# Indirect transfers of an expert stage: skipping empty places, asking three blocks ahead, and a new order for the first weight chunks

## Chip, cores and metric

One core of one Trainium2 chip runs the whole kernel. The metric is the device time of one execution in microseconds (us); a time quoted for a kernel is the median of its runs. A trace comes from one profiled execution.

## The reference, cut to what matters

A decoder block over 2048 tokens of 1024 features: a hybrid mixer (gated linear attention and differential attention), a memory cross-attention, a mixture of experts, a final RMSNorm. The change touches the experts. Each token picks the best of 4 groups and the best 2 of the 4 experts in it, so there are 4096 assignments over 16 experts. The assignments of an expert are padded to whole blocks of 128 rows:

```python
padded = ((counts + MOE_BLOCK - 1) // MOE_BLOCK) * MOE_BLOCK
dest = pad_start[e_s] + (jnp.arange(a_) - start[e_s])
xs = jnp.zeros((n_rows, h.shape[1]), h.dtype).at[dest].set(h[tok_s])
...
hid = jax.nn.silu(xb @ w_g[e]) * (xb @ w_u[e])          # one block of 128 rows, one expert
return hid @ w_d[e]
...
contrib = ys[dest] * gate_s[:, None].astype(ys.dtype)
return jax.ops.segment_sum(contrib, tok_s, num_segments=t_)
```

Counted from the reference's own inputs, the 16 experts get 209 to 328 assignments each, which makes 39 blocks in use. The last of them (block 38, counted from 0) holds 43 assignments and 85 empty places.

## The kernel before

The stages run one after another: front, mid, diff, out, cross, route, expert. Only the last two matter here.

**Route stage** (`route_phase`). VectorE works out, from the router's logits, which token sits at which place of which block, and leaves five tables in SBUF: `rows` (the token whose features a place reads, 0 for an empty place), `outs` (the row of `x3` that a place adds to; for an empty place a spare row behind the 2048 real ones), `weight` (the gate), `table` (expert of each block, whether it changed, the count of blocks). SyncE meanwhile loads expert 0's weights into `raw`. GpSimd (POOL) only fills a few constants at the start.

**Expert stage** (`expert_phase`). Every engine walks through the same `NBLK` = 47 steps, the most blocks that padding can give. Blocks 39 to 46 are wholly empty in this run; for them the matrix products are branched over, but the other instructions still run. For block b:

- POOL gathers 128 rows of `h4` (4 KB each) into `xg[b % 2]` with one indirect transfer (L2220), copies the gate column (L2229), and later scatters the block's result, added to `x3`, with a second indirect transfer (L2239). A scatter waits until the one before it has landed, because two experts may add to the same row.
- TensorE (PE) transposes the gathered rows (L2378), multiplies by gate and up weights (48 matmuls, L2383 to L2385), transposes the hidden block (L2404) and multiplies by the down weights (24 matmuls).
- ScalarE (ACT) and VectorE (DVE) split each f32 operand into a high and a low part: rows (L2268, L2321), weights of a new expert in chunks of 1024 columns (L2278, L2330), hidden block (L2295, L2355). ACT also does the SiLU (L2287). Both scale the result by the gate into `y` (L2303, L2339).

The order on POOL's queue is: gathers of blocks 0 and 1, and then for each b: gather b + 2, gate column b, scatter b - 1. A result may be written to `y[b % 2]` only once the scatter two blocks earlier has landed; POOL says so with `y_free` (L2235), which it raises inside `scatter` after that wait. In the step of block 0, ACT and DVE first split the first block's rows and then the eight weight chunks.

When 39 scatters have landed, SyncE loads the 16 row tiles of `x3` (L2208). ACT, once it is through all 47 steps, squares and sums each tile (L2310); POOL makes the scales of four tiles at a time (L2255, L2257), DVE multiplies (L2365), SyncE stores (L2211).

Of the kernel before, what the change touches and what calls it, by code (L numbers as in the profile page):

```python
# [33 lines left out]
SEQ = 2048  # L34
# [10 lines left out]
NBLK = (2 * SEQ + EXPERTS * (P - 1)) // P  # L45
# [1823 lines left out]
LAST = TOTAL + 1  # L1869


def route_phase(nc, c, b_rg, b_re, logits, rows, outs, weight, table, preload):

# [5 lines left out]
    with ExitStack() as ctx:  # L1879
# [25 lines left out]
        gate = sb("gate", [P, NT, 2])  # L1905
        val, pad, spare = sb("val", [P, NBLK]), sb("pad", [P, NBLK]), sb("spare", [P, 1])
        cps, rps = ps("cps", [P, 2, NT * EXPERTS]), ps("rps", [P, 2, NBLK])
        bias_in, set_ok, ask_exp, exp_ok, count_ok, count_mm, hot_ok, hot_used, rows_mm, step_dve, step_pool = (
            sem(n) for n in ("bias_in", "set_ok", "ask_exp", "exp_ok", "count_ok", "count_mm", "hot_ok", "hot_used",
                             "rows_mm", "step_dve", "step_pool"))  # L1910
        with nc.Block() as block:
            @block.sync
            def _(sp):
# [4 lines left out]
            @block.gpsimd  # L1918
            def _(pool):
                o = Order(pool, step_pool)  # L1920
                real = dict(allow_small_or_imprecise_dtypes=True)
                o(pool.iota(rank[:], [[-1, PER_GROUP]], base=PER_GROUP, channel_multiplier=0, **real))
                o(pool.iota(thr[:], [[P, NT]], base=0, channel_multiplier=0, **real))
                o(pool.iota(blk_id[:], [[1, NBLK]], base=0, channel_multiplier=0, **real))
                o(pool.iota(row_id[:], [[1, P]], base=0, channel_multiplier=0, **real))
                o(pool.iota(token[:], [[P, NT]], base=1, channel_multiplier=1, **real))
                o(pool.iota(spare[:], [[0, 1]], base=SEQ + 1, channel_multiplier=1, **real))
                o(pool.memset(keep[:], 1.0))
                o(pool.memset(keep[:, :, 0:1], 0.0))
                o(pool.memset(one[:], 1.0))  # L1930

                o(pool.affine_select(out=before[:], in_=one[:], compare_op=ALU.is_gt, fill=0.0, base=0,
                                     pattern=[[1, P]], channel_multiplier=-1))
                pool.sem_inc(set_ok, 1)

            @block.scalar
            def _(act):
# [20 lines left out]
            def _(dve):  # L1958
# [116 lines left out]
                dve.wait_ge(hot_used, 2 * NT // ROUND)  # L2075
                o(dve.tensor_copy(val[:], rps[:, 0, :]))
                dve.tensor_copy(weight[:], rps[:, 1, :])
                dve.tensor_scalar(rows[:], val[:], -1.0, 0.0, ALU.add, ALU.max)
                o(dve.tensor_scalar(pad[:], val[:], 0.0, spare[:, 0:1], ALU.is_equal, ALU.mult))
                dve.scalar_tensor_tensor(out=outs[:], in0=val[:], scalar=-1.0, in1=pad[:], op0=ALU.add, op1=ALU.add)  # L2080


GU_COLS = 2 * DE
# [13 lines left out]
                 w_down[bass.ds(e, 1), :, :].rearrange("a (k p) n -> p (a k) n", p=P)).then_inc(done, 16)  # L2097


def expert_phase(nc, c, h4, w_gate, w_up, w_down, rows, outs, weight, table, x3, raw, first_in, gain, out):  # L2100

# [9 lines left out]
    GU, DN = GU_COLS, D  # L2111
    DOWN = KC * GU
    ALL = DOWN + ND * DN
    with ExitStack() as ctx:
        sb, ps, sem = alloc(nc, ctx, "exp")
        wh, wl = sb("wh", [P, ALL], F32R), sb("wl", [P, ALL], F32R)
        xg = [sb(f"xg{u}", [P, D]) for u in range(2)]
        xT = sb("xT", [P, 2, KC, P], F32R)
        sg, hid = sb("sg", [P, DE]), sb("hid", [P, DE])
        hT = sb("hT", [P, 2, ND, P], F32R)  # L2120
# [7 lines left out]
        gu_dma, dn_dma, gu_raw, dn_raw, pool_go, y_out, passed, gate_ok = (sem(n) for n in (  # L2128
            "gu_dma", "dn_dma", "gu_raw", "dn_raw", "pool_go", "y_out", "passed", "gate_ok"))
        y_free = sem("y_free")  # L2130
        x_in = [sem(f"x_in{u}") for u in range(2)]
        RAW_TILES = RAW_COLS // D
        more = sb("more", [P, NT - RAW_TILES, D])
        gb, sq = sb("gb", [P, D]), sb("sq", [P, 2, D], BF16)
# [25 lines left out]
        with nc.Block() as block:  # L2160
# [53 lines left out]
            @block.gpsimd  # L2214
            def _(pool):
                def gather(b):

                    pool.wait_ge(s["x_turned"], upto(b - 2))
                    pool.sem_inc(pool_go, 1)
                    pool.indirect_dma_start(out=xg[b % 2][:], out_offset=None, in_=h4[:, :],  # L2220
                                            in_offset=bass.IndirectOffsetOnAxis(ap=rows[:, b:b + 1], axis=0)
                                            ).then_inc(x_in[b % 2], 16)

                def gates(b):

                    pool.wait_ge(s["y_low"], upto(b - 2))
                    pool.wait_ge(s["y_high"], upto(b - 2))
                    pool.sem_inc(pool_go, 1)
                    pool.tensor_copy(gcol[b % 2][:], weight[:, b:b + 1]).then_inc(gate_ok, 1)  # L2229

                def scatter(b):

                    if b:
                        pool.wait_ge(y_out, 16 * b)
                    pool.sem_inc(y_free, 1)  # L2235
                    pool.wait_ge(s["y_low"], upto(b))
                    pool.wait_ge(s["y_high"], upto(b))
                    pool.sem_inc(pool_go, 1)
                    pool.indirect_dma_start(out=x3[:, :], out_offset=bass.IndirectOffsetOnAxis(ap=outs[:, b:b + 1], axis=0),  # L2239
                                            in_=y[b % 2][:], in_offset=None, compute_op=ALU.add).then_inc(y_out, 16)  # L2240

                pool.sem_inc(y_free, 1)
                gather(0)
                gather(1)
                for b in range(NBLK):
                    if b + 2 < NBLK:
                        gather(b + 2)
                    gates(b)
                    if b:
                        scatter(b - 1)  # L2250
                scatter(NBLK - 1)
                for q in range(NT // 4):
                    four = slice(4 * q, 4 * q + 4)
                    pool.wait_ge(ss_ok, 4 * q + 4)
                    pool.tensor_tensor(ms[:, four], ss[:, four], c.eps[:], ALU.add).then_inc(ms_ok, 1)  # L2255
                    pool.wait_ge(ms_ok, q + 1)
                    pool.tensor_tensor(rs[:, four], ms[:, four], c.half[:], ALU.pow).then_inc(rs_ok, 1)  # L2257
                pool.wait_ge(y_out, 16 * NBLK)

            @block.scalar  # L2260
            def _(act):
# [3 lines left out]
                def rows_high(b):  # L2265
                    act.wait_ge(s["x_turned"], upto(b))
                    for half in range(2):
                        act.activation(xT[:, 0, 4 * half:4 * half + 4, :].rearrange("p k n -> p (k n)"), xps[:, half, :],  # L2268
                                       ACT.Copy).then_inc(s["x_hi"], 1)
# [11 lines left out]

                def step(b, u, pair, first, last):
                    if first:
                        rows_high(0)
                        round_weights(0, gu_raw, "gu_hi", "gu_ok", 0, KC, GU)
                    act.wait_ge(s["gu_mm"], upto(b))
                    act.activation(sg[:], gups[:, 0, :], ACT.Silu).then_inc(s["silu_ok"], 1)  # L2287
                    if not last:
                        rows_high(b + 1)
                        round_weights(b + 1, gu_raw, "gu_hi", "gu_ok", 0, KC, GU)  # L2290
                    if not first:
                        result(b - 1, 1 - u)
                    round_weights(b, dn_raw, "dn_hi", "dn_ok", DOWN, ND, DN)
                    act.wait_ge(s["h_turned"], upto(b))
                    act.activation(hT[:, 0, :, :].rearrange("p k n -> p (k n)"), hps[:], ACT.Copy).then_inc(s["hT_hi"], 1)  # L2295
                    if last:
                        result(b, u)
# [15 lines left out]
            def _(dve):  # L2313
# [26 lines left out]

                def step(b, u, pair, first, last):
                    if first:
                        rows_low(0)
                        rest_of_weights(0, "gu_ok", "gu_hi", 0, KC, GU)
                    dve.wait_ge(s["silu_ok"], upto(b))
                    dve.wait_ge(s["h_turned"], upto(b - 1))
                    dve.tensor_tensor(hid[:], sg[:], gups[:, 1, :], ALU.mult).then_inc(s["hid_ok"], 1)
# [95 lines left out]
def trunk(nc, x, mem, norm_mix_g, w_in, w_gla_a2, b_gla_a, gla_norm_g, diff_norm_g, lambda_q1, lambda_k1,  # L2443
# [12 lines left out]
    with ExitStack() as ctx:  # L2456
# [32 lines left out]
        with ExitStack() as cross:  # L2489
            logits = cross.enter_context(nc.sbuf_tensor("logits", [P, NT, GROUPS + EXPERTS], F32))  # L2490
            with ExitStack() as fold:
# [1 line left out]
                out_phase(nc, c, x, mixed, w_out[0], x2, wqk, wqk_d)  # L2493
                cross_phase(nc, c, x2, wqk, wvo_d, w_router_grp[0], w_router_exp[0],
                            norm_ffn_g[0], x3, h4, logits)
            rows = cross.enter_context(nc.sbuf_tensor("rows", [P, NBLK], I32))
            outs = cross.enter_context(nc.sbuf_tensor("outs", [P, NBLK], I32))
            weight = cross.enter_context(nc.sbuf_tensor("weight", [P, NBLK], F32))
            table = cross.enter_context(nc.sbuf_tensor("table", [P, LAST + 1], I32))
            with ExitStack() as expert:  # L2500
                raw = expert.enter_context(nc.sbuf_tensor("raw", [P, RAW_COLS], F32))
                first_in = sem("first_in")

                def load_first(sp):
                    load_gate_up(sp, raw, w_e_gate[0], w_e_up[0], 0, first_in)
                    load_down(sp, raw, w_e_down[0], 0, first_in)

                route_phase(nc, c, b_router_grp[0], b_router_exp[0], logits, rows, outs, weight, table, load_first)
                expert_phase(nc, c, h4, w_e_gate[0], w_e_up[0], w_e_down[0], rows, outs, weight, table, x3, raw, first_in,
                             norm_final_g, out)  # L2510


# [22 lines left out]
```

## Time and profile before

| what | value |
|---|---|
| median of 3 runs (lowest, highest) | 2758.62 us (2757.85, 2764.22) |
| the profiled execution's own time | 2760.01 us |
| its span in the trace | 2758.3 us |
| PE busy, share of the span | 2478.5 us, 90% |
| DVE, ACT, POOL busy | 1210.9, 969.0, 386.9 us |
| expert stage in the trace | about 1950 us to the end |
| DMA of the whole span | 412.08 MB, 149 GB/s |

Times in rows are us from the start of the span. The profiled execution took 1.4 us more than the median, and 1.7 us of its own time lie outside the span. A busy share is a mean over stages, so each stage has to be read by itself.

### The profile page before, as it was taken

Reading aid. Unit: us, or ns where it says so; the run is one execution under the profiler, and the core shown is the slowest. Engines: PE = TensorE matmul, PEld = TensorE weight load, DVE = VectorE, ACT = ScalarE, POOL = GpSimd, SP = SyncE. Lnnn points to the kernel's source line nnn. Section 1 sums busy time; section 2 is a strip of 40 time slices with the busy share of each in tenths; the row PEclk is TensorE's granted clock in tenths of the full one; section 3 lists DMA queues with packets and bytes.
Section 4 is the critical chain, followed back from the end, with each engine's and each line's share of the span. In section 5 each row is a group of like instructions: output and inputs, shape, how many; then the busy total and the mean of one; then the engine's idle time right before and its main releaser. Section 6 shows DMA issues by size and latency. Waiting matters only on the chain. (4 is left out here: it accounts for less than half of the span.)

```text
span 2758.3 us, 39964 instructions
## 1 busy us (share of the span) xinstructions
PE 2478.5 (90%) x14176; PEld 2084.4 (76%) x14176; DVE 1210.9 (44%) x2172; ACT 969.0 (35%) x1801; POOL 386.9 (14%) x602
## 2 busy tenths in 40 slices
PE   7999889999699989979978999994799999999961
PEld 6888778888588867658866888884688888888851
DVE  4222243333466667752212333334454555455434
ACT  4332221111465667651001222220244444344323
POOL 1000001111323232220000000000011111111223
PEclk9999989999899999989988999996799999999985
DMA  5433245443624241436433222123366775657557
GB/s 196 161 134 119 81 166 178 149 157 134 216 69 127 69 154 62 148 129 233 171 124 145 76 77 91 61 84 130 130 194 202 243 240 160 211 167 241 153 156 239
DMA packets 202278, 412.08 MB, mean 149 GB/s; under 512 B 18448, under 2 KB 96560, under 8 KB 200240
## 3 DMA queue, kind: packets, MB, share of 16 engines
q1 hardware_dynamic: 163568, 345.49, 35.4%
q0 software_dynamic: 13536, 49.29, 7.3%
q10 hardware_dynamic: 25056, 15.73, 1.9%
q8 instruction: 74, 1.21, 0.2%
q14 instruction: 44, 0.36, 0.0%
HBM read 276.77 MB, written 133.69 MB: 149 GB/s over the span
## 5 line engine op out<-in xcount | busy, mean ns | idle before, releaser
L2383 PE MATMUL exp_gups<-exp_wh,exp_xT 128*128 128x512 f32 x624 | 247.9, 397 | 4.7 <-DVE exp_wl L2330 3.5
L2385 PE MATMUL exp_gups<-exp_wh,exp_xT 128*128 128x512 f32 x624 | 244.3, 391 | 0.0
L2384 PE MATMUL exp_gups<-exp_wl,exp_xT 128*128 128x512 f32 x624 | 243.9, 391 | 0.0
L2330 DVE TENSOR_TENSOR exp_wl<-raw,exp_wh 128x1024 fp32r<-128x1024 f32 x192 | 220.9, 1220 | 19.6 <-ACT exp_wh L2278 19.0
L858 PE MATMUL mid_job<-hts,mid_w 128*128 128x256 f32 x1536 | 189.8, 282 | 17.8 <-POOLq L649 10.0
L858 PEld LDWEIGHTS mid_job<-hts,mid_w 128*128 128x128 f32 x1536 | 183.5, 190 | 20.4 <-POOLq L649 10.2
L1602 PE MATMUL cross_sc<-wqk,cross_hT 128*128 128x512 f32 x768 | 186.4, 402 | 2.0 <-DVE cross_hT L1771 2.0
L445 PE MATMUL front_job<-front_w,hts 128*128 128x512 f32 x768 | 185.4, 400 | 1.4 <-DVE hts L355 1.4
L2278 ACT ACTIVATE exp_wh<-raw 128x1024 fp32r<-128x1024 f32 x192 | 185.5, 1054 | 1.4 <-issue 0.4
L1602 PE MATMUL cross_acc<-cross_wvo,cross_pT 128*128 128x512 f32 x768 | 179.5, 393 | 0.0
L1602 PEld LDWEIGHTS cross_sc<-wqk,cross_hT 128*128 128x128 f32 x768 | 146.5, 193 | 35.7 <-DVE cross_hT L1771 2.4
L445 PEld LDWEIGHTS front_job<-front_w,hts 128*128 128x128 f32 x768 | 144.6, 190 | 34.9 <-DVE hts L355 1.8
L1602 PE MATMUL out_acc<-out_w,out_oT 128*128 128x512 f32 x720 | 167.0, 391 | 0.0
L1602 PEld LDWEIGHTS cross_acc<-cross_wvo,cross_pT 128*128 128x128 f32 x768 | 143.5, 189 | 29.6
L2239 POOL DMA_INDIRECT x<-exp_y,outs x47 | 75.2, 1599 | 604.2 <-DVE exp_y L2339 546.4
L1196 ACT ACTIVATE diff_pr<-diff_pr,diff_nmx 128x128 f32<-128x128 f32 (+15 forms) x128 | 152.6, 1192 | 17.7 <-DVE diff_nmx L1304 16.8
L1602 PEld LDWEIGHTS out_acc<-out_w,out_oT 128*128 128x128 f32 x720 | 134.1, 188 | 27.2
L1412 PE MATMUL diff_ops<-diff_v,diff_aT 128*128 128x128 f32 x1088 | 148.8, 277 | 0.4 <-ACT diff_o_sb L1211 0.4
L2383 PEld LDWEIGHTS exp_gups<-exp_wh,exp_xT 128*128 128x128 f32 x624 | 117.7, 189 | 28.8 <-DVE exp_wl L2330 3.9
L2385 PEld LDWEIGHTS exp_gups<-exp_wh,exp_xT 128*128 128x128 f32 x624 | 117.7, 189 | 25.5
L1412 PEld LDWEIGHTS diff_ops<-diff_v,diff_aT 128*128 128x128 f32 x1088 | 136.0, 194 | 0.7 <-issue 0.6
L2384 PEld LDWEIGHTS exp_gups<-exp_wl,exp_xT 128*128 128x128 f32 x624 | 117.9, 189 | 23.7
(311 smaller groups left out, 4316.6 us busy)
## 6 DMA issues: line engine op xcount, KB each, us to landing
raw<-in_w_e_gate SPq DMA_DIRECT2D x16, 2048.0 KB, 13.3
raw<-in_w_e_up SPq DMA_DIRECT2D x16, 2048.0 KB, 18.1
raw<-in_w_e_down SPq DMA_DIRECT2D x16, 2048.0 KB, 8.6
hl<-hts SPq DMA_DIRECT2D x8, 2048.0 KB, 10.5
hts<-hl SPq DMA_DIRECT2D x7, 2048.0 KB, 10.6
front_xin<-in_x SPq DMA_DIRECT2D x16, 512.0 KB, 5.6
hi_d<-mid_qk_hi SPq DMA_DIRECT2D x32, 256.0 KB, 3.5
lo_d<-mid_qk_lo SPq DMA_DIRECT2D x32, 256.0 KB, 3.9
```

What stands on the lines that cost most here:

```text
L445: last = pe.matmul(job[:, j % 4, :], hts[t // 2 % 2][:, a, k, (t % 2) * P:(t % 2 + 1) * P], w[:, b, k, col:col + 512], start=(k == 0 and a ...
L858: last = pe.matmul(job[:, (6 * n + h + h // 2) % 3, m * GT:(m + 1) * GT], w[:, a, k, cols], buffer(n)[:, b, k, :], start=(k == 0 and a == ...
L1196: act.activation(pr[w][m][:, 0:(i + 1) * P], pr[w][m][:, 0:(i + 1) * P], ACT.Exp, scale=-1.0, bias=nmx[w][:, m, chunks(i) - 1:chunks(i)], ...
L1412: last = pe.matmul(ops[:, n % 2, 0:DV], aT[:, g % 4, b, :], v[n // NT % 2][:, t, :], start=(t == 0), stop=(t == i))
L1602: last = pe.matmul(dst, left[:, a, k, :], right[:, b, k, cols], start=(n == 0), stop=(n == len(passes) - 1))
L2239: pool.indirect_dma_start(out=x3[:, :], out_offset=bass.IndirectOffsetOnAxis(ap=outs[:, b:b + 1], axis=0), in_=y[b % 2][:], in_offset=None ...
L2278: act.activation(wh[:, cols], raw[:, cols], ACT.Copy).then_inc(s[name], 1)
L2330: dve.tensor_tensor(wl[:, cols], raw[:, cols], wh[:, cols].bitcast(F32), ALU.subtract).then_inc(s[name], 1)
L2383: pe.matmul(dst, left[:, 0, k, :], wh[:, cols], start=first, stop=False)
L2384: pe.matmul(dst, left[:, 0, k, :], wl[:, cols], start=False, stop=False)
L2385: return pe.matmul(dst, left[:, 1, k, :], wh[:, cols], start=False, stop=last)
```

## The change

Both indirect transfers use the table `outs`, in which an empty place names a row past the last token, and both get a bound (`bounds_check=SEQ - 1, oob_is_err=False`) by which such a place is skipped; `rows` is gone. The two buffers `xg` are made before the route stage, cleared by POOL in it, and their first two gathers are issued at its end, as soon as `outs` is written. In the expert stage POOL gathers block 2 first and then, for each b, block b + 3. For block 0, ACT rounds three weight chunks before it touches the rows (`AHEAD = 3`), DVE likewise.

```diff
+def gather_rows(pool, h4, outs, xg, b, done):
+    pool.indirect_dma_start(out=xg[b % 2][:], out_offset=None, in_=h4[:, :],
+                            in_offset=bass.IndirectOffsetOnAxis(ap=outs[:, b:b + 1], axis=0),
+                            bounds_check=SEQ - 1, oob_is_err=False).then_inc(done, 16)
...
                 pool.sem_inc(set_ok, 1)
+                for u in range(2):
+                    pool.memset(xg[u][:], 0.0).then_inc(xg_clear, 1)
+                pool.wait_ge(xg_clear, 2)
+                pool.wait_ge(outs_ok, 1)
+                pool.sem_inc(asked, 1)
+                for b in range(2):
+                    gather_rows(pool, h4, outs, xg, b, rows_in[b])
...
-                dve.tensor_scalar(rows[:], val[:], -1.0, 0.0, ALU.add, ALU.max)
                 o(dve.tensor_scalar(pad[:], val[:], 0.0, spare[:, 0:1], ALU.is_equal, ALU.mult))
-                dve.scalar_tensor_tensor(out=outs[:], in0=val[:], scalar=-1.0, in1=pad[:], op0=ALU.add, op1=ALU.add)
+                dve.scalar_tensor_tensor(out=outs[:], in0=val[:], scalar=-1.0, in1=pad[:], op0=ALU.add, op1=ALU.add).then_inc(outs_ok, 1)
...
                     pool.wait_ge(s["x_turned"], upto(b - 2))
                     pool.sem_inc(pool_go, 1)
-                    pool.indirect_dma_start(out=xg[b % 2][:], out_offset=None, in_=h4[:, :],
-                                            in_offset=bass.IndirectOffsetOnAxis(ap=rows[:, b:b + 1], axis=0)
-                                            ).then_inc(x_in[b % 2], 16)
+                    gather_rows(pool, h4, outs, xg, b, x_in[b % 2])
...
                     pool.indirect_dma_start(out=x3[:, :], out_offset=bass.IndirectOffsetOnAxis(ap=outs[:, b:b + 1], axis=0),
-                                            in_=y[b % 2][:], in_offset=None, compute_op=ALU.add).then_inc(y_out, 16)
+                                            in_=y[b % 2][:], in_offset=None, bounds_check=SEQ - 1, oob_is_err=False,
+                                            compute_op=ALU.add).then_inc(y_out, 16)
...
-                gather(0)
-                gather(1)
+                gather(2)
                 for b in range(NBLK):
-                    if b + 2 < NBLK:
-                        gather(b + 2)
+                    if b + 3 < NBLK:
+                        gather(b + 3)
                     gates(b)
                     if b:
                         scatter(b - 1)
...
-                        rows_high(0)
-                        round_weights(0, gu_raw, "gu_hi", "gu_ok", 0, KC, GU)
+                        act.wait_ge(gu_raw, 1)
+                        for k in range(KC):
+                            if k == AHEAD:
+                                rows_high(0)
+                            cols = slice(k * GU, (k + 1) * GU)
+                            act.activation(wh[:, cols], raw[:, cols], ACT.Copy).then_inc(s["gu_hi"], 1)
...
-                        rows_low(0)
-                        rest_of_weights(0, "gu_ok", "gu_hi", 0, KC, GU)
+                        for k in range(KC):
+                            if k == AHEAD:
+                                rows_low(0)
+                            cols = slice(k * GU, (k + 1) * GU)
+                            dve.wait_ge(s["gu_hi"], k + 2)
+                            dve.tensor_tensor(wl[:, cols], raw[:, cols], wh[:, cols].bitcast(F32), ALU.subtract).then_inc(s["gu_ok"], 1)
```

## Rows read from the trace of the kernel before

**Rows 1.** First line of the profile's page.

```profile
span 2758.3 us, 39964 instructions
```

**Rows 2.** Windows: stretch, length; busy PE, PEld, DVE, ACT, POOL; clock, DMA share, GB/s.

```profile
1990.00:2640.00 650.00, 650.00 (x3080) 539.97 (x3078) 329.44 (x365) 276.55 (x364) 112.87 (x111) 1.00 0.62 196
2668.00:2704.00 36.00, 9.19 (x40) 8.00 (x41) 10.48 (x16) 8.59 (x15) 10.16 (x11) 0.59 0.97 327
```

**Rows 3.** The chain that ended last: start us, us, what.

```profile
2661.81 6.15 DMA x<-exp_y,outs
2668.92 11.34 DMA x<-exp_y,outs
...
2693.62 9.61 DMA exp_xg<-h,rows
...
2716.33 6.07 DMA x<-exp_y,outs
```

**Rows 4.** Timeline of POOL, end: start, us, engine, line, operation, [idle before, releaser].

```profile
2670.82 0.99 POOL L2220 DMA_INDIRECT exp_xg<-h,rows  x1 [0.31 <-issue]
2671.82 0.19 POOL L2229 COPY exp_gcol<-weight 128x1 f32<-128x1 f32 x1
...
2723.31 1.57 POOL L2239 DMA_INDIRECT x<-exp_y,outs  x1 [5.20 <-ACT exp_y L2303]
2730.10 1.54 POOL L2239 DMA_INDIRECT x<-exp_y,outs  x1 [5.22 <-DMA x<-exp_y,outs]
2731.11 0.77 POOL L2255 TENSOR_TENSOR exp_ms<-exp_ss,all_eps 128x4 f32<-128x4 f32 x1
2731.96 1.05 POOL L2257 TENSOR_TENSOR exp_rs<-exp_ms,all_half 128x4 f32<-128x4 f32 x1
```

**Rows 5.** Timelines of PE, DVE, ACT and SP in the stretch of empty blocks.

```profile
2661.85 1.09 PE L2378 MATMUL exp_xps<-all_ident,exp_xg 128*128 128x128 f32 x8 [1.44 <-DMA exp_xg<-h,rows]
...
2703.28 1.97 PE L2378 MATMUL exp_xps<-all_ident,exp_xg 128*128 128x128 f32 x8 [7.10 <-DMA exp_xg<-h,rows]
...
2705.91 1.29 DVE L2321 TENSOR_TENSOR exp_xT<-exp_xps,exp_xT 128x512 fp32r<-128x512 f32 x2 [5.85 <-ACT exp_xT L2268]
2707.64 0.75 DVE L2339 TENSOR_SCALAR exp_y<-exp_yps,exp_gcol 128x512 f32<-128x512 f32 x1 [0.44 <-issue]
...
2714.47 0.75 DVE L2339 TENSOR_SCALAR exp_y<-exp_yps,exp_gcol 128x512 f32<-128x512 f32 x1 [0.56 <-issue]
...
2718.99 0.69 DVE L2355 TENSOR_TENSOR exp_hT<-exp_hps,exp_hT 128x512 fp32r<-128x512 f32 x1 [1.17 <-ACT exp_hT L2295]
...
2733.13 14.44 DVE L2365 SCALAR_TENSOR_TENSOR raw<-raw,exp_rs,exp_gb 128x1024 f32<-128x1024 f32 x12 [9.80 <-POOL exp_rs L2257]
...
2723.15 1.05 ACT L2310 ACTIVATE exp_sq<-raw 128x1024 bf16<-128x1024 f32 x1
...
2668.04 8.58 SPq L2208 DMA_DIRECT2D raw<-x  x12
```

**Rows 6.** Timelines of DVE, POOL and PE where the expert stage starts.

```profile
1949.01 0.21 DVE L2080 SCALAR_TENSOR_TENSOR outs<-route_val,route_pad 128x47 int32<-128x47 f32 x1
...
1960.04 9.17 DVE L2330 TENSOR_TENSOR exp_wl<-raw,exp_wh 128x1024 fp32r<-128x1024 f32 x8 [0.22 <-ACT exp_wh L2278]
...
1950.96 1.27 POOL L2220 DMA_INDIRECT exp_xg<-h,rows  x1 [44.89 <-DVEq L2315]
1952.53 0.95 POOL L2220 DMA_INDIRECT exp_xg<-h,rows  x1 [0.30 <-issue]
...
1955.90 1.97 PE L2378 MATMUL exp_xps<-all_ident,exp_xg 128*128 128x128 f32 x8 [7.66 <-DMA exp_xg<-h,rows]
...
1961.32 0.80 PE L2383 MATMUL exp_gups<-exp_wh,exp_xT 128*128 128x512 f32 x1 [3.45 <-DVE exp_wl L2330]
```

**Rows 7.** DMA issues: name, queue, operation, count, KB each, us from issue to landing.

```profile
mixed<-diff_fin SPq DMA_DIRECT2D x64, 64.0 KB, 1.6
raw<-x SPq DMA_DIRECT2D x12, 512.0 KB, 13.1
```

More of the change, by code:

```diff
@@ L1869, with route_phase @@
 LAST = TOTAL + 1
-def route_phase(nc, c, b_rg, b_re, logits, rows, outs, weight, table, preload):
+def gather_rows(pool, h4, outs, xg, b, done):
+    pool.indirect_dma_start(out=xg[b % 2][:], out_offset=None, in_=h4[:, :],
+                            in_offset=bass.IndirectOffsetOnAxis(ap=outs[:, b:b + 1], axis=0),
+                            bounds_check=SEQ - 1, oob_is_err=False).then_inc(done, 16)
+def route_phase(nc, c, b_rg, b_re, logits, h4, xg, rows_in, outs, weight, table, preload):
     NR = GROUPS + EXPERTS
@@ L1907, in route_phase @@
         cps, rps = ps("cps", [P, 2, NT * EXPERTS]), ps("rps", [P, 2, NBLK])
-        bias_in, set_ok, ask_exp, exp_ok, count_ok, count_mm, hot_ok, hot_used, rows_mm, step_dve, step_pool = (
+        bias_in, set_ok, ask_exp, exp_ok, count_ok, count_mm, hot_ok, hot_used, rows_mm, step_dve, step_pool, outs_ok, xg_clear, asked = (
             sem(n) for n in ("bias_in", "set_ok", "ask_exp", "exp_ok", "count_ok", "count_mm", "hot_ok", "hot_used",
-                             "rows_mm", "step_dve", "step_pool"))
+                             "rows_mm", "step_dve", "step_pool", "outs_ok", "xg_clear", "asked"))
         with nc.Block() as block:
@@ L2097, in load_down, with expert_phase @@
                  w_down[bass.ds(e, 1), :, :].rearrange("a (k p) n -> p (a k) n", p=P)).then_inc(done, 16)
-def expert_phase(nc, c, h4, w_gate, w_up, w_down, rows, outs, weight, table, x3, raw, first_in, gain, out):
+def expert_phase(nc, c, h4, w_gate, w_up, w_down, xg, x_in, outs, weight, table, x3, raw, first_in, gain, out):
     ND = DE // P
@@ L2113, in expert_phase @@
     ALL = DOWN + ND * DN
+    AHEAD = 3
     with ExitStack() as ctx:
@@ L2116, in expert_phase @@
         wh, wl = sb("wh", [P, ALL], F32R), sb("wl", [P, ALL], F32R)
-        xg = [sb(f"xg{u}", [P, D]) for u in range(2)]
         xT = sb("xT", [P, 2, KC, P], F32R)
@@ L2130, in expert_phase @@
         y_free = sem("y_free")
-        x_in = [sem(f"x_in{u}") for u in range(2)]
         RAW_TILES = RAW_COLS // D
@@ L2495, in trunk @@
                             norm_ffn_g[0], x3, h4, logits)
-            rows = cross.enter_context(nc.sbuf_tensor("rows", [P, NBLK], I32))
             outs = cross.enter_context(nc.sbuf_tensor("outs", [P, NBLK], I32))
@@ L2502, in trunk @@
                 first_in = sem("first_in")
+                xg = [expert.enter_context(nc.sbuf_tensor(f"xg{u}", [P, D], F32)) for u in range(2)]
+                rows_in = [sem(f"rows_in{u}") for u in range(2)]
                 def load_first(sp):
@@ L2506, in load_first @@
                     load_down(sp, raw, w_e_down[0], 0, first_in)
-                route_phase(nc, c, b_router_grp[0], b_router_exp[0], logits, rows, outs, weight, table, load_first)
-                expert_phase(nc, c, h4, w_e_gate[0], w_e_up[0], w_e_down[0], rows, outs, weight, table, x3, raw, first_in,
+                route_phase(nc, c, b_router_grp[0], b_router_exp[0], logits, h4, xg, rows_in, outs, weight, table, load_first)
+                expert_phase(nc, c, h4, w_e_gate[0], w_e_up[0], w_e_down[0], xg, rows_in, outs, weight, table, x3, raw, first_in,
                              norm_final_g, out)
```

## The prediction, made before the changed kernel was run

> **What bounds the kernel now.** I read the page first, then the windows of the expert stage, then the chain that ended last, and at its two ends the timelines. The page gives the span on which the sum is made, 2758.3 us [rows 1]. The windows split the expert stage in two. From 1990 to 2640 us PE is busy 650.00 of 650.00 us at the full clock (1.00, the level of 2.4 GHz); DVE, ACT and POOL do 329, 277 and 113 us in it [rows 2]. Nothing that makes a gather or a scatter shorter or earlier there can be worth anything: PE waits for none. From 2668 to 2704 PE has 9.19 us of work in 36 us while the DMA engines are taken 97% of the time at 327 GB/s [rows 2]. This is where the eight wholly empty blocks pass. The chain shows what they wait for: scatters that follow one another, 6.15 us for the last block in use, 11.34 us for the first empty one, which runs beside the final loads of `x3`, 6.07 us for a late one, and once a gather of 9.61 us [rows 3]. So the place to cost is from about 2660 us, when PE's real work ends, to 2723.15 us, when ACT, through its 47 steps, squares the first tile [rows 5]; and the first 12 us of the stage, where PE waits 7.66 us for the first rows and 3.45 us for the first weight chunk [rows 6].
>
> **Costed at nothing.** Clearing `xg` and waiting for `outs`: POOL idles 44.89 us before its first gather [rows 6], and two fills of 128x1024 lie in that; without the cover they would be two POOL operations ahead of the first gather. Asking three blocks on, in the middle of the stage: the gather's wait for the transposes of block b + 1 now stands on POOL ahead of gate column b and scatter b - 1. Those transposes come right after block b's 48 gate and up matmuls, and result b - 1 only after 24 more, so nothing behind the wait is held; and the gather that lands earlier meets a PE without idle time [rows 2]. Skipped places in blocks in use: also under PE, except in the last block. The reference's inputs leave it 43 rows, so its scatter may land sooner than 6.15 us [rows 3] and the loads of `x3` may start before 2668.04 [rows 5]. Since ACT and not the loads decides when the squares begin, I count nothing.
>
> **Start.** Today `outs` is written at 1949.22 and the first gather starts at 1950.96, 1.74 us later, in the next stage [rows 6]. Issued inside the route stage it can gain at most that. Some 0.7 us from semaphore to issue will stay, so I take 1.1 us. The reordered chunks could add the 1.2 us of one chunk (9.17 / 8, [rows 6]). Against this the route stage now ends only after both gathers are issued, 1.27 + 0.30 + 0.95 = 2.5 us [rows 6], and all engines enter late: three chunks on DVE, 3.4 us, then its 1.29 us of rows [rows 5], end about where rows and one chunk ended before. Bounds: 1.5 us lost (entry 2.5 us late, 1.1 got back) and 3.0 us won (1.74 + 1.2). **Taken: 1.1 us won.**
>
> **Empty blocks.** What does an empty block cost when its transfers carry nothing? Three loops have to turn once per block.
> - The scatter loop: issue to landing, plus 0.91 us from landing to the next issue (2716.33 + 6.07 = 2722.40, and the next at 2723.31 [rows 3, 4]). The trace has no scatter that moves nothing. From below it is bounded by POOL's own 1.54 us [rows 4], from above by the 6.07 us of a whole one alone [rows 3]. The nearest row for the rest is the smallest transfer, 1.6 us for 64 KB [rows 7]; 1.6 + 1.6 = 3.2 us, an estimate, which makes this loop 4.1 us.
> - POOL's own loop: scatter 1.6, gap 0.31, gather 0.99, gate column about 0.2, then 0.91 to the next scatter: 4.0 us [rows 4].
> - The operand loop: eight transposes at the low clock (0.50 to 0.59, about the level of 1.2 GHz [rows 2]) from 2703.28, DVE done with the rows at 2705.91 + 1.29 = 2707.20 [rows 5], which is 3.9 us, and 0.4 to 0.5 us until PE can transpose again: 4.4 us. It is the longest, so I take **4.4 us per block**, where the chain has 7.0 (6.07 + 0.91) to 12.3 us (11.34 + 0.96).
>
> Now the times. The transposes of block 41 wait 1.44 us for a gather until 2661.85 [rows 5]. Asked a block earlier it has long landed: 2660.4. Block 42's follow 4.3 us on, 2664.7, and DVE's `y` comes 4.36 us after them (2703.28 to 2707.64 [rows 5]): y of block 40 at 2669.1, after scatter 38 landed at 2667.96 [rows 3], which it needs. Four blocks on, y of block 44 stands at 2669.1 + 4 x 4.4 = 2686.7. From there to the first square: today y 44 is at 2714.47 and the low part of block 46 ends at 2718.99 + 0.69 = 2719.68; y 46 could follow 0.6 us later and take 0.7, so the square could start at 2720.9, 6.4 us after y 44 [rows 5]. It started at 2723.15, since scatter 44 landed at 2722.40. New first square: 2693.1. **30.0 us won.** The loads of `x3`, 16 x 0.52 MB = 8.4 MB from 2668.04, need 26 us even at 327 GB/s [rows 2, 5, 7], so all but the last tiles are there by then, and a later tile is squared later anyway.
>
> **End.** After the first square DVE's first product comes at 2733.13, 9.98 us on [rows 5]. Four squares take 4.2 us of that. POOL then is held by the last scatter's issue until 2731.11, and adds 0.77 and 1.05 us [rows 4]. With the last scatters 4.4 us and less apart, POOL is free by the fourth square: 4.25 + 0.1 + 0.85 + 1.05 + 0.1 = 6.4 us. The 25.2 us from first product to end stay, being 16 products on DVE and the last stores. **3.5 us won.**
>
> **Sum.** 1.1 + 30.0 + 3.5 = 34.6 us. On the span, 2758.3 - 34.6 = 2723.7. The profiled execution took 2760.01 and the median is 2758.62, so against the median it is 2724.0 us.
>
> **Rivals.**
> - *Completions wait behind the final loads.* A scatter beside these loads took 11.34 us, alone 6.07 [rows 3]. If the 3 to 4 us of delay are queueing and not bytes, an empty scatter beside them takes 3.2 + 3.6 = 6.8 us, a block 7.7 us, for as long as they fly, some 24 us. Three blocks at 7.7 and the rest at 4.4 put scatter 42 at 2692.0, scatter 44 at 2700.8, landed at 2704.0, the first square at 2704.8, 11.7 us later than above: 2735.7. For it: the 97% of [rows 2]. Against it: an empty scatter has no rows to read and add. The Trainium skill (DMA: Bandwidth & Descriptors, Queues, rings and completion order) says that each engine goes round-robin between rings by packets, by which a completion waits for a packet and not for the loads; no row here shows an empty transfer. A scatter that costs its whole 6.07 us still, alone as beside loads, makes a block 7.0 us and the square 2710.8: 2741.7.
> - *Skipping saves nothing.* If a skipped place still costs what a row costs, beside the loads too, the scatters keep their 7.0 to 12.3 us, the earlier gathers only remove the wait of 9.61 us behind which the next scatter was about due anyway, and the start is left: 2754 to 2758.
> - *The bounded form is dear on POOL.* A test per place could lengthen both instructions. In the middle they have 17.7 us per block (3080 PE instructions, at 8 + 48 + 4 + 24 = 84 a block, are 36.7 blocks in 650 us [rows 2]), so it would stay hidden; in the tail POOL's loop becomes the bound. Seven intervals now take 2730.10 - 2668.92 = 61.2 us, 8.7 each [rows 3, 4]. With 1.4 us of gaps, the two instructions would have to exceed 7.3 us together, against 2.6 now, before it is slower; at 5 us each, 11.4 a block, it is 7 x 2.7 = 19 us slower less 4.6 us: 2773. Nothing speaks for it but that no row has the form.
>
> **How the numbers follow.** The forecast has 0.65: its own range is 2716 (4.1 us a block, y of block 40 at 2667.5, start 3.0) to 2731. Queueing or a dear empty scatter, 2731 to 2745, 0.18. Nothing saved, 0.09. Dear on POOL, 0.04. The other 0.04 is an even larger gain or a middle one. Some 8 us, 0.3%, is about what a measurement of this kernel can tell from no change. Faster by more: 0.65 + 0.18 + 0.04 = 0.87; within it 0.09; slower 0.04. The range reaches from 2716 to 2742, the second rival's worse half left out.
>
> **What would show it.** Step by step: the first gather near 1949.9 and the first gate matmul near 1960.2; PE still 650 of 650 us in the middle, shifted; empty scatters that land in about 3 us, 4.4 us apart; the transposes of empty blocks waiting for ACT or DVE and not for a gather; the first square near 2692; a first product 6.4 us behind it and the end 25.2 us after that. It is wrong if empty scatters land in 6 us or more, or if POOL's indirect instructions grow beyond 2 us.

## The result: less than half of the gain forecast

The changed kernel takes 2743.2 us (median of 4 runs, 2742.3 to 2745.0) against 2758.2 us before, measured beside it: a ratio of 0.9941, 95% interval 0.9929 to 0.9954. That is 15 us faster. The forecast was 2724.0 us with a range of 2716 to 2742: the direction was right, the gain less than half of the 34.6 us, and the time 1.2 us outside the range. The two profiled spans differ by 15.3 us, so the traces can carry the account.

The first lines of the changed kernel's page, and its DMA rows (queue, packets, MB, share of 16 engines):

```profile
span 2743.0 us, 40047 instructions
...
DMA packets 202279, 396.38 MB, mean 145 GB/s; under 512 B 22288, under 2 KB 100400, under 8 KB 200240
...
q0 software_dynamic: 13536, 33.58, 5.2%
```

The same rows on the page of the kernel before, which the prediction had not used:

```profile
DMA packets 202278, 412.08 MB, mean 149 GB/s; under 512 B 18448, under 2 KB 96560, under 8 KB 200240
...
q0 software_dynamic: 13536, 49.29, 7.3%
```

The skip does what it says for bytes: 47 x 128 - 4096 = 1920 places are empty, twice 1920 x 4 KB is 15.7 MB, and that is what q0 lost. It does not do so for packets: q0 has as many as before, and 3840 of them, two per empty place, are now under 512 B. A skipped place is a small packet (8 bytes in the DMA records of the trace), not nothing.

**The middle** is as it was. Windows of the changed kernel (columns as in [rows 2]), the middle and the stretch in which the final loads of `x3` fly:

```profile
1990.00:2630.00 640.00, 640.00 (x3032) 531.63 (x3032) 325.93 (x360) 274.22 (x360) 102.59 (x108) 1.00 0.61 189
2673.00:2698.00 25.00, 9.79 (x40) 7.56 (x41) 10.63 (x16) 9.27 (x16) 8.53 (x9) 0.57 0.87 336
```

PE is busy for 640.00 of 640.00 us at the full clock, against 650.00 of 650.00. Beside the loads the DMA engines are still taken 87% of the time, now at 336 GB/s.

**The start** got longer. SP's, POOL's, ACT's, PE's and DVE's timelines of the changed kernel, to be read against [rows 6]:

```profile
1958.80 0.34 SPq L2209 DMA_DIRECT2D exp_gb<-in_norm_final_g  x1
...
1950.95 1.33 POOL L1874 DMA_INDIRECT xg<-h,outs  x1 [42.30 <-issue]
1952.58 1.00 POOL L1874 DMA_INDIRECT xg<-h,outs  x1 [0.30 <-issue]
...
1960.40 2.95 ACT L2299 ACTIVATE exp_wh<-raw 128x1024 fp32r<-128x1024 f32 x3 [44.97 <-SPq L2187]
...
1960.50 1.94 PE L2396 MATMUL exp_xps<-all_ident,xg 128*128 128x128 f32 x8 [11.50 <-issue]
1966.36 0.79 PE L2401 MATMUL exp_gups<-exp_wh,exp_xT 128*128 128x512 f32 x1 [3.92 <-DVE exp_xT L2335]
...
1949.67 0.21 DVE L2093 SCALAR_TENSOR_TENSOR outs<-route_val,route_pad 128x47 int32<-128x47 f32 x1
```

The first gather starts 1.28 us after `outs` (before 1.95), and POOL has issued both by 1953.58. Nothing happens then for 5 us: SP's first transfer of the expert stage (`exp_gb`) is issued at 1958.80, 9.13 us after `outs`, and ACT's first weight chunk follows at 1960.40. PE does not wait for rows any more; it waits for the stage to begin. From `outs` to the first gate matmul it is 16.7 us, before 12.3: 4.4 us lost. `y` of the last block in use (38) comes at 2664.65, before at 2660.18, 4.47 us later. (`outs` itself stands 0.66 us later in this trace, and 0.57 us come back between the first gate matmul and that `y`. Over the traces of all runs `outs` stands between 1946.8 and 1952.8, so such shifts say nothing of the change.)

**The empty blocks.** The chain of the changed kernel over the scatters of blocks 38 to 45 (start, us, what):

```profile
2667.29 6.15 DMA x<-exp_y,outs
...
2674.45 7.75 DMA x<-exp_y,outs
...
2683.21 7.23 DMA x<-exp_y,outs
...
2691.46 5.63 DMA x<-exp_y,outs
...
2698.10 2.75 DMA x<-exp_y,outs
...
2701.87 4.94 DMA x<-exp_y,outs
...
2707.78 2.74 DMA x<-exp_y,outs
...
2711.49 2.73 DMA x<-exp_y,outs
```

Beside it the loads, DVE's `y` of blocks 38 to 41 and the two marks of the end (SP's, DVE's and ACT's timelines, changed kernel):

```profile
2673.52 6.08 SPq L2220 DMA_DIRECT2D raw<-x  x12
2679.64 2.77 SPq L2220 DMA_DIRECT2D exp_more<-x  x4
...
2664.65 0.75 DVE L2353 TENSOR_SCALAR exp_y<-exp_yps,exp_gcol 128x512 f32<-128x512 f32 x1 [4.42 <-PE exp_yps L2403]
...
2673.59 0.75 DVE L2353 TENSOR_SCALAR exp_y<-exp_yps,exp_gcol 128x512 f32<-128x512 f32 x1 [0.80 <-POOLq L2245]
2682.38 0.75 DVE L2353 TENSOR_SCALAR exp_y<-exp_yps,exp_gcol 128x512 f32<-128x512 f32 x1 [4.80 <-POOLq L2245]
...
2718.21 14.44 DVE L2383 SCALAR_TENSOR_TENSOR raw<-raw,exp_rs,exp_gb 128x1024 f32<-128x1024 f32 x12 [6.77 <-POOL exp_rs L2267]
...
2711.26 1.05 ACT L2324 ACTIVATE exp_sq<-raw 128x1024 bf16<-128x1024 f32 x1
```

An empty scatter alone lands in 2.73 us. The three that run beside the loads take 7.75, 7.23 and 5.63 us, and the chain passes through every one: each scatter waits for the landing of the one before it, and the wait in front of `y` is POOL's `y_free` (L2245), raised when the scatter two blocks back has landed. From `y` of block 38 to the first square it is 46.6 us, before 62.97: 16.4 us won where 30.0 were forecast. The end is as forecast: 6.95 us from first square to first product (before 9.98, forecast 6.4), then 24.8 us to the end (25.2).

The sum of the traces: -4.47 + 16.4 + 3.4 = 15.3 us.

### The profile page after: what moved, and what is told of

Same layout as the page of the kernel before. It is cut to its first block and busy times, and to the rows that moved or that the text cites. A ratio compares the mean times of both kernels' runs of the same rounds, so it can differ in the third digit from the quotient of the medians.

```text
span 2743.0 us, 40047 instructions
## 1 busy us (share of the span) xinstructions
PE 2477.3 (90%) x14176; PEld 2081.8 (76%) x14176; DVE 1210.2 (44%) x2171; ACT 969.0 (35%) x1801; POOL 383.6 (14%) x604
## 3 DMA queue, kind: packets, MB, share of 16 engines
q0 software_dynamic: 13536, 33.58, 5.2%
## 5 line engine op out<-in xcount | busy, mean ns | idle before, releaser
L2344 DVE TENSOR_TENSOR exp_wl<-raw,exp_wh 128x1024 fp32r<-128x1024 f32 x184 | 211.7, 1220 | 19.5 <-ACT exp_wh L2288 17.3
L858 PEld LDWEIGHTS mid_job<-hts,mid_w 128*128 128x128 f32 x1536 | 184.6, 189 | 20.8 <-DVE mid_w L741 10.3
L2288 ACT ACTIVATE exp_wh<-raw 128x1024 fp32r<-128x1024 f32 x184 | 177.9, 1054 | 1.6 <-issue 0.6
L1196 ACT ACTIVATE diff_pr<-diff_pr,diff_nmx 128x128 f32<-128x128 f32 (+15 forms) x128 | 152.6, 1192 | 17.6 <-DVE diff_nmx L1304 16.7
L2365 DVE TENSOR_TENSOR exp_hid<-exp_sg,exp_gups 128x512 f32<-128x512 f32 x47 | 32.2, 685 | 232.0 <-ACT exp_sg L2301 232.0
```

Of the source, the lines that this page charges most:

```text
L858: last = pe.matmul(job[:, (6 * n + h + h // 2) % 3, m * GT:(m + 1) * GT], w[:, a, k, cols], buffer(n)[:, b, k, :], start=(k == 0 and a == ...
L1196: act.activation(pr[w][m][:, 0:(i + 1) * P], pr[w][m][:, 0:(i + 1) * P], ACT.Exp, scale=-1.0, bias=nmx[w][:, m, chunks(i) - 1:chunks(i)], ...
L2288: act.activation(wh[:, cols], raw[:, cols], ACT.Copy).then_inc(s[name], 1)
L2344: dve.tensor_tensor(wl[:, cols], raw[:, cols], wh[:, cols].bitcast(F32), ALU.subtract).then_inc(s[name], 1)
```

## The experiments

The questions were three. Does the route stage end when both gathers are *issued* (the prediction) or when they have *landed* (theory A)? Is an empty block dear because its small packets queue beside the loads of `x3` (theory Q), or because its transfers cost that much anywhere? And which part of the change makes the gain?

### Where the first gathers are issued

```diff
                 pool.wait_ge(xg_clear, 2)
-                pool.wait_ge(outs_ok, 1)
-                pool.sem_inc(asked, 1)
-                for b in range(2):
-                    gather_rows(pool, h4, outs, xg, b, rows_in[b])
...
-                gather(2)
+                for b in range(3):
+                    gather(b)
```

> The changed kernel with one part undone: the first two gathers are issued at the start of the expert stage again (the clearing of xg stays in the route stage). Theory A, the route stage cannot end until the gathers issued in it have landed: the expert stage starts 0.7 us after outs is written (9.1 us in the changed kernel), the first gate matmul comes 10.5 to 12 us after outs (16.5 in the changed kernel, 12.1 before), and the whole is 4.5 to 6 us shorter than the changed kernel, near 2738 us. Theory B, the lost time comes from the two issues and from the new order of chunks and rows: the start is at most 2.5 us earlier than in the changed kernel, the time 2740 to 2743 us. The tail is the same in both.

One gather in each stage:

```diff
-                for b in range(2):
-                    gather_rows(pool, h4, outs, xg, b, rows_in[b])
+                gather_rows(pool, h4, outs, xg, 0, rows_in[0])
...
+                gather(1)
                 gather(2)
```

> The changed kernel, but with only the first gather issued in the route stage; the second follows in the expert stage. Theory A, the stage waits for the landing of what it issued: the first gather lands some 5 us after its issue, and the expert stage starts about 0.7 us behind that, 6.5 to 7 us after outs against 9.1 with two gathers. Theory B, the stage waits only for POOL to have issued: it starts 3 to 3.5 us after outs.

With none in the route stage: 2738.8 us, ratio 0.9928 (0.9914 to 0.9941). With one: 2740.9 us, 0.9939 (0.9924 to 0.9954). SP's, PE's and DVE's timelines with none:

```profile
1948.62 0.34 SPq L2205 DMA_DIRECT2D exp_gb<-in_norm_final_g  x1
...
1955.01 1.97 PE L2393 MATMUL exp_xps<-all_ident,xg 128*128 128x128 f32 x8 [8.02 <-DMA xg<-h,outs]
1959.10 0.79 PE L2398 MATMUL exp_gups<-exp_wh,exp_xT 128*128 128x512 f32 x1 [2.13 <-DVE exp_xT L2332]
...
1947.66 0.21 DVE L2089 SCALAR_TENSOR_TENSOR outs<-route_val,route_pad 128x47 int32<-128x47 f32 x1
```

With one (SP, POOL, PE, DVE):

```profile
1954.59 0.34 SPq L2208 DMA_DIRECT2D exp_gb<-in_norm_final_g  x1
...
1949.19 1.33 POOL L1874 DMA_INDIRECT xg<-h,outs  x1 [41.95 <-issue]
...
1962.15 0.79 PE L2401 MATMUL exp_gups<-exp_wh,exp_xT 128*128 128x512 f32 x1 [3.92 <-DVE exp_xT L2335]
...
1947.91 0.21 DVE L2092 SCALAR_TENSOR_TENSOR outs<-route_val,route_pad 128x47 int32<-128x47 f32 x1
```

From `outs` to the stage's first transfer: 0.96 us with no gather in the route stage, 6.68 with one, 9.13 with two. With one, POOL has issued it at 1950.52, and with two it has issued both at 1953.58. In the DMA records the last packet of these gathers ends at 1953.44 with one and at 1957.63 with two, and the stage's first transfer follows 1.15 and 1.17 us later. The stage waits for the landing: theory A holds. To the first gate matmul it is 11.4, 14.2 and 16.7 us. The intervals of the times with none, one and two gathers overlap, so it is the traces that show this.

### The order of the first chunks, and how far ahead to ask

On the kernel with both gathers back in the expert stage:

```diff
-    AHEAD = 3
+    AHEAD = 0
```

> As the run with the gathers back in the expert stage, and the first block's rows ahead of all weight chunks again (AHEAD = 0). Theory A: the order is worth about 1 us for the better, so the first gate matmul comes 12 us after outs, as before the change, 0.5 to 1.5 us later than with the chunks ahead. Theory B, the order itself costs time: it comes 1 us or more earlier than with the chunks ahead.

2738.2 us, 0.9922 (0.9907 to 0.9937): no difference from 2738.8 that can be measured. In the trace it is 12.9 us from `outs` to the first gate matmul against 11.4, so chunks first seem worth some 1.5 us there, too little for the total to show.

```diff
-                for b in range(3):
+                for b in range(2):
                     gather(b)
                 for b in range(NBLK):
-                    if b + 3 < NBLK:
-                        gather(b + 3)
+                    if b + 2 < NBLK:
+                        gather(b + 2)
```

> The first two gathers in the expert stage, both transfers skip empty places, but POOL asks for rows two blocks on as before the change. If asking three blocks on is worth nothing in itself, as the prediction has it for the middle of the stage, the time is that of three blocks on, 2737 to 2741 us. If it hides the gathers that land slowly beside the loads, it is 2742 to 2750 us.

2738.8 us, 0.9931 (0.9914 to 0.9947): asking one block earlier moves nothing in the total that can be measured. In the traces it is 47.3 us from `y` of block 38 to the first square with two blocks ahead and 45.75 with three, a difference that the total does not show.

### Which skip makes the gain

The kernel before with the scatter's bound alone:

```diff
-                                            in_=y[b % 2][:], in_offset=None, compute_op=ALU.add).then_inc(y_out, 16)
+                                            in_=y[b % 2][:], in_offset=None, bounds_check=SEQ - 1, oob_is_err=False,
+                                            compute_op=ALU.add).then_inc(y_out, 16)
```

> The kernel before, with empty places skipped in the scatters alone: gathers two blocks on, empty places read row 0, rows ahead of all weight chunks. If the scatters carry the tail, most of the gain is here: 2740 to 2746 us. If whole gathers beside the loads (10 us each, asked only after the scatter two blocks earlier) set the pace next, it is 2746 to 2753 us.

And the kernel with both gathers in the expert stage without it (the lines above the other way round; empty places add to the spare row as before):

> The first two gathers in the expert stage, empty places skipped in the gathers alone; the scatters write all 128 rows, empty ones to the spare rows. Theory Q: the scatters carry the tail, so nearly the whole gain goes; empty scatters take 6 us alone and 8 to 11 us beside the loads, and the time is 2751 to 2758 us. If the gathers carried it, the time would stay near 2740 us.

The scatter's bound alone gives 2742.0 us, 0.9947 (0.9931 to 0.9964), as much as the whole change (0.9941). All the rest without it, and with the first gathers in the expert stage, gives 2758.2 us, 1.0006 (0.9996 to 1.0016): nothing. The chain of the kernel without the scatter's bound, empty blocks:

```profile
2666.08 10.90 DMA x<-exp_y,outs
...
2677.94 9.01 DMA x<-exp_y,outs
...
2687.91 9.02 DMA x<-exp_y,outs
...
2697.89 5.80 DMA x<-exp_y,outs
```

With the scatter's bound alone, gathers of whole rows come onto the chain beside the loads instead:

```profile
2667.16 9.26 DMA exp_xg<-h,rows
...
2684.41 7.58 DMA exp_xg<-h,rows
...
2698.09 2.74 DMA x<-exp_y,outs
```

From `y` of block 38 to the first square this takes 50.7 us, with the gathers skipped too 47.3 (two blocks ahead) and 45.75 (three; the kernel with both gathers in the expert stage).

### Loads after the empty scatters

```diff
-                sp.wait_ge(y_out, blocks * 16)
+                sp.wait_ge(y_out, NBLK * 16)
```

> The changed kernel, but SyncE starts the final loads of x3 only when all 47 scatters have landed instead of the 39 in use. Theory Q, the empty transfers of blocks 39 to 41 are slow because their small packets queue behind those of the final loads: all eight empty scatters now land in 2.7 to 3.5 us and follow each other every 3.7 to 4.6 us (8.8, 8.3 and 6.6 us for the first three in the changed kernel). Theory W, the waiting is on POOL or in the steps of the other engines: the first three stay 6.5 us or more apart. The time is near that of the changed kernel in either case, 2736 to 2748 us, since the loads begin some 30 us later and the squares then wait for them.

POOL's timeline of this kernel, the scatters of blocks 39 to 42, and ACT's first square:

```profile
2676.48 1.60 POOL L2249 DMA_INDIRECT x<-exp_y,outs  x1 [3.88 <-DVE exp_y L2353]
2680.26 1.60 POOL L2249 DMA_INDIRECT x<-exp_y,outs  x1 [0.63 <-issue]
2684.03 1.60 POOL L2249 DMA_INDIRECT x<-exp_y,outs  x1 [0.61 <-issue]
2687.81 1.60 POOL L2249 DMA_INDIRECT x<-exp_y,outs  x1 [0.63 <-issue]
...
2710.43 1.06 ACT L2324 ACTIVATE exp_sq<-raw 128x1024 bf16<-128x1024 f32 x1 [9.90 <-DMA raw<-x]
```

Without the loads the same scatters follow each other in 3.8 us (8.76, 8.25 and 6.64 beside them), and DVE's `y` of blocks 40 to 44 stand 4.4 to 4.9 us apart: it is the operand loop that now sets the pace, at the 4.4 us of the prediction. ACT is through its 47 steps 33.7 us after `y` of block 38, where the prediction had 32.9. Theory Q holds: beside the loads the empty transfers are slow, without them they are not. The time is a miss for both theories, 2753.0 us, 0.9978 (0.9968 to 0.9987), above the 2748 us at most that both expected: the first square waits 9.90 us for its load, and the last tiles land later still. What the empty blocks gave back, the late loads took.

### Going round the empty blocks

POOL reads the count of blocks and branches past both transfers of a block that is not in use; PE branches past its transposes, so that the row operands of such a block are those of an earlier one and nothing of theirs is written. On the kernel with both gathers in the expert stage:

```diff
-                    gather_rows(pool, h4, outs, xg, b, x_in[b % 2])
+                    if b < 2 * SEQ // P:
+                        gather_rows(pool, h4, outs, xg, b, x_in[b % 2])
+                    else:
+                        with pool.If(blocks > b):
+                            gather_rows(pool, h4, outs, xg, b, x_in[b % 2])
...
-                    if b:
+                    if b >= 2 * SEQ // P:
+                        with pool.If(blocks > b - 1):
+                            pool.wait_ge(y_out, 16 * b)
+                    elif b:
                         pool.wait_ge(y_out, 16 * b)
...
+                    if b < 2 * SEQ // P:
+                        send()
+                    else:
+                        with pool.If(blocks > b):
+                            send()
...
+                    with pe.If(blocks > b):
+                        pe.wait_ge(x_in[u], 16 * (pair + 1))
                         ...
+                    with pe.Else():
+                        pe.sem_inc(s["x_turned"], 1)
```

> The first two gathers in the expert stage as above, and for the blocks that are not in use POOL branches past both transfers and past the wait for the last scatter, and TensorE past the transposes (their row operands stay those of an earlier block, and no row of theirs is written). Theory Q, the tail is set by empty transfers that queue behind the final loads: with none of them left, ACT and DVE set the pace, 4.4 us a block or less, the first square comes 28 to 34 us after the result of block 38 is scaled (45.8 us with the gathers back in the expert stage), and the time falls to 2722 to 2729 us. Theory W, something else in the steps of empty blocks costs as much: it stays at 2734 us or more.

**2723.0 us** (2721.5 to 2724.0), 0.9877 (0.9861 to 0.9894): the fastest version, 20 us below the changed kernel and 16 below the kernel that the branches were put into (2738.8 us). DVE's and ACT's timelines, blocks 38 to 41 and the first square:

```profile
2657.74 0.75 DVE L2366 TENSOR_SCALAR exp_y<-exp_yps,exp_gcol 128x512 f32<-128x512 f32 x1 [4.40 <-PE exp_yps L2419]
2661.91 0.75 DVE L2366 TENSOR_SCALAR exp_y<-exp_yps,exp_gcol 128x512 f32<-128x512 f32 x1 [0.22 <-issue]
2665.77 0.74 DVE L2366 TENSOR_SCALAR exp_y<-exp_yps,exp_gcol 128x512 f32<-128x512 f32 x1
2669.72 0.75 DVE L2366 TENSOR_SCALAR exp_y<-exp_yps,exp_gcol 128x512 f32<-128x512 f32 x1 [0.22 <-issue]
...
2688.17 1.05 ACT L2337 ACTIVATE exp_sq<-raw 128x1024 bf16<-128x1024 f32 x1
```

No `y` waits for POOL any more; from `y` of block 38 to the first square it is 30.4 us (45.75 without the branches, 46.6 in the changed kernel), though the loads fly at the same time.

The same branches in the kernel before, with nothing of the change:

> The kernel before with nothing of the change: no bounds, rows of empty places fetched and added as before, two blocks ahead, rows before chunks. Only the branches of the kernel with branches are put in: POOL goes past both transfers of a block that is not in use, PE past its transposes (the row operands of such a block are then those of an earlier one; nothing of theirs is written). Theory Q (an empty block is dear because its small packets stand beside the loads of x3): with no transfer at all the y's of the empty blocks are 3.4 to 4.4 us apart, the first square comes 30 to 32 us after y of block 38, as with branches on top of the skip (30.4), and the time is 2721 to 2730: skipping by bounds is then worth no more than the last block's 85 places. Rival (skipping also frees DMA time under the blocks in use): first square as above, but the time 2735 or more.

2725.4 us, 0.9879 (0.986 to 0.9898), 31.1 us from `y` of block 38 to the first square. The two intervals overlap almost wholly: with the branch, skipping by bounds is worth nothing that can be measured.

### Fewer small packets beside the loads

Of these branches only those of the gathers and of PE's transposes; empty scatters are still issued and skipped:

> The kernel with the first gathers back in the expert stage, with the branches for the gathers and PE's transposes alone; scatters of empty blocks are still issued and skipped (row operands of an empty block are those of an earlier one; nothing of theirs is written). Theory P (what delays an empty scatter beside the loads is the number of small packets in its queue, half of which are the gather's): scatters beside the loads land in 5 to 6.5 us, against 8.2, 7.0 and 5.8 with the gathers, the first square comes 39 to 43 us after y of block 38 (45.75 with the gathers), time 2732 to 2737. Theory D (the delay is a start behind the loads' packets, whatever the number): landing within 0.5 us of 8.2, 7.0, 5.8, first square 45 to 47 us after y of block 38, time 2737 to 2740.

2737.0 us, 0.9922 (0.9906 to 0.9939). The chain:

```profile
2669.71 7.73 DMA x<-exp_y,outs
...
2678.41 7.06 DMA x<-exp_y,outs
...
2686.46 4.90 DMA x<-exp_y,outs
...
2692.34 2.71 DMA x<-exp_y,outs
...
2696.03 2.70 DMA x<-exp_y,outs
```

With the gathers the first three took 8.19, 7.04 and 5.82 us. Theory D is right for two of them, and the third, which the loads' end catches, is 0.9 us shorter. The first square comes 43.0 us after `y` of block 38; like the time, that is the upper edge of what theory P expected. But 2.1 of the 2.75 us won are block 43's scatter, 2.70 us here against 4.76, which has another cause (below). So the empty scatter's delay beside the loads is hardly a matter of how many small packets stand in its queue.

The DMA records of this run's trace take the delay apart. The scatter that runs alone (block 42, issued at 2692.34) has its first packet 2.15 us after its issue and all 144 within 0.25 us. Block 39's, beside the loads, has its first packet 5.09 us after the issue, spreads them over 2.03 us, and lands 0.61 us after the last one (0.32 alone). Of the 5.0 us of delay 2.9 thus lie before the first packet, 1.8 in the spread and 0.3 behind. In the spread its packets stand between those of the loads: packets for its places go out for 1.19 us (0.10 alone) before the first of the 16 that close the transfer, and the commonest distance between two of them is 0.16 us, the time of one 4 KB packet of the loads. Why the first packet starts so late is not settled by these runs.

## Why the prediction was wrong, step by step

- **What bounds the kernel**: right. The middle is worth nothing, the empty blocks are on the chain.
- **Costed at nothing**: right for the clearing of `xg` (two fills of 0.95 us, over by 1908.7, some 42 us before POOL's first gather), for three blocks ahead (2738.8 us with two as with three) and for the bounded forms, which do not hold POOL: 1.60 us a scatter as before, 1.05 a gather against 0.99. The last block's scatter, with 43 rows to add, still took 6.15 us; it was counted as no gain.
- **Start**: the first step that failed, 1.1 us won forecast and 4.4 lost, 5.5 us together. The prediction put the end of the route stage "after both gathers are issued", 2.5 us. It ends after they have landed: 6.68 us with one, 9.13 with two. The lower bound of that term, 1.5 us lost, did not reach there, since it took issuing for the only cost of moving an instruction across a stage's end. The 0.7 us that were to stay between `outs` and the first issue stood on no row; 1.07 us stayed (1949.88 to 1950.95). Of its parts, the earlier first gather was worth 0.7 us and not 1.1, and the chunks ahead some 1.5 us, near the 1.2 of the working.
- **Empty blocks**: the term that was mis-sized, 30.0 us forecast, 16.4 measured, and most of the miss. In its own pieces: `y` of block 40 was to come 8.9 us after that of block 38 and came 8.94 after it. The next four blocks were to take 4 x 4.4 = 17.6 us and took 27.9 (2673.59 to 2701.47): +10.3. From there to the first square it took 9.8 instead of 6.4 us: +3.4, of which 2.2 are block 43's slow scatter (below). The two loops of that step were sized well by themselves (an empty scatter alone 2.73 us against the estimate of 3.2, the operand loop 4.4 to 4.9 us without loads); what failed is the choice of the longest. Beside the loads the scatter loop is 8.76, 8.25 and 6.64 us long, and the estimate for an empty transfer was taken without them, although the same rows showed 11.34 us beside the loads and 6.07 alone [rows 3]. By the prediction's own sign, "empty scatters land in 6 us or more", two of the three were outside it.
- **The rival that happened** is the first, "completions wait behind the final loads", given 0.18: its 6.8 us per scatter were 7.75, 7.23 and 5.63, its delay of 11.7 us was 13.7. Its 2735.7 us with the 5.5 of the start and these 2.0 more is 2743.2. Either miss alone would have left the time in the range; both together did not. That 2743.2 lies in that rival's band, 2731 to 2745, is in part the start's doing. The Trainium skill (DMA: Bandwidth & Descriptors, Queues, rings and completion order) had been read as speaking against this rival: an engine drains a whole packet, typically 9 to 17 descriptors, from one ring before it turns to the other. With 4 KB rows at 336 GB/s over 16 engines that is, as an estimate, 1.8 to 3.3 us a turn. The 2.9 us before the first packet have that size, but no run ties them to it; the spread does not agree with such turns, as a scatter's small packets are drawn out over 2.0 us, mostly 0.16 us apart, the time of a single packet of the loads.
- **End**: right, 3.5 forecast, 3.4 measured.
- **The other rivals**: skipping did save; of the bytes all, of the time only what the packets left. The bounded form was not dear on POOL.

The sum closes: 2724.0 + 5.5 + 13.6 + 0.1 = 2743.2 us.

**Block 43.** Its empty scatter took 4.94 us in the changed kernel and 4.4 to 4.8 us in three others, after the loads had ended, and 2.7 us where the empty gathers were branched past. The DMA records show what met it: a 16 KB transfer of instructions (queue q8 of the page, kind `instruction`) from 2704.27 to 2705.75. By 2704.28 the scatter has 135 of its 144 packets out; the other nine start from 2705.74 on. In the three others such a transfer (0.9 to 1.3 us) likewise falls on this scatter and its last packets start as it ends; where the gathers were branched past, it is over at 2697.53, before the scatter's first packet at 2698.17. So these 2.2 us are an accident of timing and no part of what the change costs or gives.

**Still open.** Why the first packet of an empty scatter starts 2.9 us later beside the loads.

## What to carry to other kernels

A transfer whose places are all skipped still has its packets, its landing and its place in a queue: price it beside the traffic that it will meet, not alone, and where whole transfers are empty, branch round them. An instruction moved ahead of a stage's end can hold that end until its transfer has landed; look at what the end waits for before counting the head start. When two loops are close in a quiet stretch, the one that touches the busy resource is the one to take.

## What the runs showed of the hardware

- A bounds-checked indirect transfer sends a small packet (8 bytes) for each skipped place: 13536 packets on q0 with and without the bounds, 3840 more under 512 B, 15.7 MB less.
- An empty scatter lands in 2.73 us alone and in 4.9 to 8.2 us beside plain loads that take the engines 87% of the time: its first packet starts up to 2.9 us later, and its 144 packets spread over 2.0 us instead of 0.25. The loads land about as they do without it (medians of the two groups of loads 9.2 and 14.8 us, 8.0 and 15.1 us where the empty transfers were branched past).
- A 16 KB transfer of instructions that fell on an empty scatter held back 9 of its 144 packets for 1.5 us, and the scatter landed 2.2 us later (4.94 against 2.73 us).
- The stage in which POOL issues indirect gathers did not end until they had landed: 0.96, 6.68 and 9.13 us from `outs` to the next stage's first transfer with none, one and two of them.
